# Gate and up of a gated feed-forward by seven block products, with a moved vector load, two interleaved projections and another last norm

## The edit

Gate and up. One chunk of gate and up together is a product of a 2 × 2 block matrix (two halves of the inner dimension by gate and up) with another one (two halves of the inner dimension by two halves of the tokens). Before it is made of eight block products; now of seven, with sums of blocks formed beforehand and sums of products afterwards. Each block product is 4 slices × 3 terms = 12 matmuls of 272 columns. The weight blocks are A11, A21 (gate) and A12, A22 (up), the sums S1 to S4, and X1 to X4 are the sums on the tokens' side.

```diff
+PARTS = ["A11", "S1", "S2", "A12", "S3", "A22", "S4"]
+PART_OF = {1: "A11", 2: "A12", 3: "S4", 4: "A22", 5: "S1", 6: "S2", 7: "S3"}
+def products():
+    out = [(1, 0)]
+    for c in range(FC):
+        out += [(5, c), (6, c), (2, c), (7, c)] + [(1, c + 1)] * (c + 1 < FC) + [(4, c), (3, c)]
+    return {x: n + 1 for n, x in enumerate(out)}, out
...
+            for c in range(3, FC):
+                eng.wait_ge(*product_done(2, c - 2))
+                load_gate(c)
+                eng.wait_ge(*product_done(4, c - 2))
+                load_up(c)
...
+            def weight_sum(c, q):
+                x, y, op = {1: ("A21", "A22", ALU.add), 2: ("S1", "A11", ALU.subtract), 3: ("A11", "A21", ALU.subtract), 4: ("A12", "S2", ALU.subtract)}[q]
...
+                tt(w_half(c, f"S{q}", w_set), w_half(c, x, w_set), w_half(c, y, w_set), op).then_inc(S["weights_summed"], 1)
+            def half_low(c, part):
+                eng.wait_ge(*past("half_high", half_count(c, part)))
...
+                tt(w_half_lo(c, part), w_half(c, part, w_set), f32(w_half_hi(c, part)), ALU.subtract).then_inc(S["half_split"], 1)
...
+            def c12(c):
+                eng.wait_ge(*product_done(3, c))
+                tt(sil[:, c % 2, HT:TT], bank(bank_c[c % 2])[:, 0:HT], kept[1], ALU.add).then_inc(S["c_made"], 1)
...
+                tt(sil[:, c % 2, :], sil[:, c % 2, :], rs, ALU.mult).then_inc(S["gate_scaled"], 1)
+            def middle(c):
...
+                tt(mid[:, c, 0:HT], bank(bank_a[c % 2])[:, 0:HT], sil[:, c % 2, 0:HT], ALU.mult)
+                tt(mid[:, c, HT:TT], mid[:, c, HT:TT], sil[:, c % 2, HT:TT], ALU.mult).then_inc(S["mid_new"], 1)
...
+                if c == 1:
+                    eng.wait_ge(*past("root_done", 1))
+                    link(eng.reciprocal(rs, rt))
```

The start. Nine small transfers move from ScalarE's queue to SP's, behind the input and ahead of the first slabs, and all ten copies of the turned input are VectorE's (before, seven, and three ScalarE's). The first two projections are interleaved slice by slice:

```diff
+            eng.dma_start(log_dt[:, :], a["ssm_log_dt"].rearrange("l (j g) -> (l j) g", g=2)).then_inc(S["rows_in"], 16)
...
+            def first_two():
+                names = EARLY[0:2]
+                for k in range(KC):
+                    eng.wait_ge(S["normed"], k + 1)
+                    for name in names:
...
+                        for h in range(2):
...
+                            ins = three_terms(pair[pair_of[name]][0:m, h, 0:HT], w_hi, w_lo, u_hi0[:, k, cols], uT_r[:, k, cols], k == 0, k == KC - 1)
```

The last norm. ScalarE squares each finished slice, GpSimd adds the squares up, ten small products with ones give the sums per token; VectorE multiplies each slice by the last norm's weights before it is turned back, and the scaling by the root's reciprocal is shared (tiles 0, 2 and 4 VectorE's, 1 and 3 ScalarE's):

```diff
+                eng.tensor_scalar(yT[:, c, :], hT[:, c, :], vec[:, 112 + c:113 + c], None, ALU.mult).then_inc(S["y_new"], 1)
...
+            for t in Y_DVE:
...
+                eng.tensor_scalar(ytok[t][0:n, :], whole(t % 4)[0:n, :], small[0:n, 85 + t:86 + t], None, ALU.mult).then_inc(S["y_made"], 1)
```

More of the change, by code:

```diff
@@ L151, in plan_gemms @@
         group(("wo", c), plain_steps(slab("wo", c), KC))
-    for c in range(FC):
-        for kind in ("gate", "up"):
-            group((kind, c), plain_steps(slab(kind, c), KC))
-            if (kind, c) == ("gate", 0):
-                group(("norm", 1), None)
     for m in range(KC):
@@ L459, in x_bank @@
         def x_bank(q):
[L461 removed]
+            return bank(q % 4)
         def x_home(q):
@@ L801, in _ @@
                     split(n)
-                if n in add_at:
-                    add_square(*add_at[n])
+                for at_n, k in add_at.get(n, ()):
+                    add_square(at_n, k)
+                if n == len(slabs) - 1:
+                    for k in range(KC - HI_RING, KC - 1):
+                        add_square(3, k)
         def tile_of(m):
@@ L1196, in _ @@
                 if c:
-                    mid_part(c - 1)
-                    high_after(("up", c - 1))
-                high_after(name)
-            mid_part(FC - 1)
-            high_after(("up", FC - 1))
+                    silu(c - 1)
+                keep(c, 1, 6, bank_a[s])
+                if more:
+                    for part in ("S1", "S2", "A12", "S3"):
+                        half_high(c + 1, part)
+                else:
+                    for m in range(4):
+                        mid_part(m)
@@ new lines, in _ @@
+                keep(c, 2, 7, bank_a[s])
+                if more:
+                    half_high(c + 1, "A22")
+                    half_high(c + 1, "S4")
+                    keep(c + 1, 0, 1, bank_a[1 - s])
+                else:
+                    for m in range(4, 12):
+                        mid_part(m)
+                if c == 0:
+                    for h in range(2):
+                        eng.wait_ge(*past("norm_sum", 1))
+                        ins = eng.activation(rt[:, h * HT:(h + 1) * HT], bank(norm_banks[h])[:, 0:HT], ACT.Sqrt, bias=eps_t[:, :], scale=1.0 / D)
+                    ins.then_inc(S["root_done"], 1)
@@ L1203, in down_parts @@
+            first = split_index[step_slab("wo", KC - 1)] + 1
+            eng.wait_ge(*product_done(3, FC - 2))
+            weights_high(first)
+            silu(FC - 1)
+            for m in range(12, 16):
+                mid_part(m)
+            weights_high(first + 1)
+            for m in range(16, FC):
+                mid_part(m)
+            weights_high(first + 2)
             def down_parts(k):
@@ L1212, in _, with last_square @@
             root(2, rt)
+            def last_square(k):
+                eng.wait_ge(S["h_new"], k + 1)
+                square(3, k)
             for c in range(KC):
@@ L1740, in _ @@
+            for m in range(4, 8):
+                mid_low(m)
+            c12(FC - 1)
+            for m in range(8, 12):
+                mid_low(m)
+            middle(FC - 1)
+            for m in range(12, FC):
+                mid_low(m)
             for c in range(KC):
                 eng.wait_ge(*done(("down", c)))
-                eng.tensor_tensor(halves(hT[:, c, :]), halves(hT[:, c, :]), both(pair_of[("down", c)]), ALU.add).then_inc(taken[pair_of[("down", c)]], 1)
+                if c:
+                    eng.wait_ge(S["u_new"], 2 * KC + c)
+                eng.tensor_tensor(halves(rt), both(pair_of[("down", c)]), halves(rs), ALU.mult).then_inc(taken[pair_of[("down", c)]], 1)
@@ L1939, in _ @@
                 rows = P if s < 4 else NS
-                ins = eng.matmul(whole(1)[:, s * P:s * P + rows], ones[0:rows, :], rs_diag[0:rows, s, 0:rows], start=True, stop=True)
+                ins = eng.matmul(whole(3)[:, s * P:s * P + rows], ones[0:rows, :], rs_diag[0:rows, s, 0:rows], start=True, stop=True)
             ins.then_inc(S["rs_spread"], 1)
@@ new lines, in _ @@
+            for n, (i, c) in enumerate(product_list):
+                product(i, c)
+                if (i, c) == (4, 0):
+                    eng.wait_ge(S["sq_added"], KC - 1)
+                    eng.wait_ge(*out_of(("wo", KC - 1)))
+                    for h in range(2):
+                        ins = eng.matmul(bank(norm_banks[h])[:, 0:HT], ones, sq_sum[:, h * HT:(h + 1) * HT], start=True, stop=True)
+                    ins.then_inc(S["norm_sum"], 1)
+            eng.wait_ge(S["mid_new"], FC - 1)
```

442 lines of the change are left out of this document (344 added, 98 removed).

## The program it belongs to

```python
def layer_front(h, lw):
    z = rmsnorm(h, lw['attn_norm']) @ lw['w_in']
    ...
def layer_back(h, outs, ng, so, mg, p_l, lw):
    ...
    h = h + (mg[:, :, 0] * a + mg[:, :, 1] * s) @ lw['w_o']
    f = rmsnorm(h, lw['ffn_norm'])
    h = h + (jax.nn.silu(f @ lw['w_ffn_gate']) * (f @ lw['w_ffn_up'])) @ lw['w_ffn_down']
    g = jax.nn.sigmoid(rmsnorm(h, lw['ple_norm']) @ lw['w_ple_gate'])
    return h + g * (p_l @ lw['w_ple'])
...
    y_prompt = rmsnorm(hp, final_norm)
    y_sample = rmsnorm(hs, final_norm)
```

## Baseline

| | us |
|---|---|
| three runs | 1109.92, 1114.2, 1116.05 |
| median | 1114.2 |
| the profiled execution | 1115.03 |
| its span | 1113.2 |
| wo's first addition to the first feed-forward matmul | 589.16 to 631.27 |
| feed-forward, to the first down matmul | 631.27 to 899.57 |

### One profiled run, no edit

How to read it: one execution, slowest core, us unless ns; L and a number is a source line. 1 busy time by engine, 2 the same in 40 slices (tenths; PEclk the granted TensorE clock), 3 DMA queues, 4 the chain that set the end, 5 groups by cost and what they waited for, 6 DMA issues and landing times.

```text
span 1113.2 us, 20077 instructions
## 1 busy us (share of the span) xinstructions
PE 1066.8 (96%) x8625; PEld 1015.8 (91%) x8625; DVE 471.7 (42%) x975; ACT 405.5 (36%) x702; POOL 345.9 (31%) x169
## 2 busy tenths in 40 slices
PE   5999999999999999988999999999999999999996
PEld 4899999998999966656899999999999999999995
DVE  4996886104432247753673243322322320110544
ACT  5456322344222267855323332222223222222313
POOL 2542322331000010021435524334334444544320
PEclk9899999998999999999999999999999999999998
DMA  9543273867238015156623322332323322332402
GB/s 234 125 107 97 77 231 89 255 189 238 87 72 103 1 44 221 49 167 215 195 79 93 89 83 80 92 94 78 95 80 92 90 78 81 93 93 82 132 20 81
DMA packets 164707, 125.23 MB, mean 112 GB/s; under 512 B 21195, under 2 KB 153771, under 8 KB 162828
## 3 DMA queue, kind: packets, MB, share of 16 engines
q1 hardware_dynamic: 160696, 106.92, 35.0%
q0 software_dynamic: 3456, 16.78, 4.4%
q10 hardware_dynamic: 468, 0.27, 0.1%
HBM read 110.18 MB, written 15.69 MB: 113 GB/s over the span
## 4 chain that ended last, share of the span: by engine, by line
PE 84%; DVE 4%; ACT 3%; issue 3%; POOL 2%; DMA 2%; SPq 1%; ACTq 1%; DVEq 0%; POOLq 0%
PE pair L1810 20%; PE pair L1812 20%; PE pair L1811 19%; PE pair L1992 3%; PE pair L1993 3%; PE pair L1994 3%; PE pair L1817 3%; PE pair L2138 2%; POOL ring_r L743 2%; PE pair L2115 1%; PE pair L2125 1%; DMA ring<-in_w_in 1%; PE pair L1987 1%; DVE arena L1240 1%; SPq L611 1%
## 5 line engine op out<-in xcount | busy, mean ns | idle before, releaser
L743 POOL TENSOR_TENSOR ring_r<-ring,ring_r 128x1024 fp32r<-128x1024 f32 (+2 forms) x123 | 293.5, 2395 | 491.5 <-ACT ring_r L852 489.0
L1811 PE MATMUL pair<-uT_r,ring_r 128*128 128x272 f32 (+1 forms) x1328 | 383.9, 289 | 0.0
L1810 PE MATMUL pair<-arena_r,ring_r 128*128 128x272 f32 (+1 forms) x1008 | 297.0, 295 | 5.4 <-DVE uT_r L1240 3.3
L1812 PE MATMUL pair<-arena_r,ring_r 128*128 128x272 f32 (+1 forms) x1008 | 294.0, 292 | 0.0
L1810 PE MATMUL pair<-zT_r,ring_r 128*128 128x272 f32 x928 | 270.5, 292 | 0.0
L1812 PE MATMUL pair<-zT_r,ring_r 128*128 128x272 f32 x928 | 268.5, 289 | 0.0
L1811 PEld LDWEIGHTS pair<-uT_r,ring_r 128*128 128x128 f32 (+1 forms) x1328 | 250.8, 189 | 0.7
L1810 PEld LDWEIGHTS pair<-arena_r,ring_r 128*128 128x128 f32 (+1 forms) x1008 | 190.8, 189 | 7.8 <-DVE uT_r L1240 4.2
L1812 PEld LDWEIGHTS pair<-arena_r,ring_r 128*128 128x128 f32 (+1 forms) x1008 | 190.7, 189 | 0.4
L1810 PEld LDWEIGHTS pair<-zT_r,ring_r 128*128 128x128 f32 x928 | 174.7, 188 | 0.4
L1812 PEld LDWEIGHTS pair<-zT_r,ring_r 128*128 128x128 f32 x928 | 174.6, 188 | 0.0
(11 more groups left out here) (332 smaller groups left out, 1377.8 us busy)
## 6 DMA issues: line engine op xcount, KB each, us to landing
ring<-in_w_in SPq DMA_DIRECT2D x26, 512.0 KB, 4.2
ring<-in_w_ffn_gate SPq DMA_DIRECT2D x22, 512.0 KB, 3.8
ring<-in_w_ffn_up SPq DMA_DIRECT2D x22, 512.0 KB, 3.8
ring<-in_w_ffn_down SPq DMA_DIRECT2D x16, 512.0 KB, 4.0
gate_spill<-arena SPq DMA_DIRECT2D x16, 272.0 KB, 5.1
ring<-in_w_o SPq DMA_DIRECT2D x8, 512.0 KB, 4.0
ring<-in_w_ple_gate SPq DMA_DIRECT2D x8, 512.0 KB, 4.0
arena<-gate_spill SPq DMA_DIRECT2D x2, 1904.0 KB, 13.2
```

What stands on the lines that cost most here:

```text
L743: eng.tensor_tensor(ring_r[:, n % RING, 0:slab_size(n)], ring[:, n % RING, 0:slab_size(n)], hi, ALU.subtract).then_inc(S["slab_split"], 1)
L1810: eng.matmul(out, w_hi, x_hi(k)[:, cols], start=n == 0, stop=False)
L1811: eng.matmul(out, w_hi, x_lo(k)[:, cols], start=False, stop=False)
L1812: ins = eng.matmul(out, w_lo, x_hi(k)[:, cols], start=False, stop=n == len(steps) - 1)
```

## On the chip

New time over old: 0.9829, so faster.

The changed kernel takes 1093.4 us (median of four runs, 1092.34 to 1095.52), the kernel before 1113.59 beside it: a ratio of 0.9829, with a 95% interval from 0.9803 to 0.9854. That is 20 us or 1.7% faster; 1093 was forecast. The profiled execution took 1092.62, its span is 1090.8. The sum came out almost exactly, but four of its terms did not: the waits at the edges of the stage and the start came out better than forecast, the clock and the end worse. The terms are what there is to learn from.

The account below looks back on a forecast made before the run. TensorE, busy 96% of the span and never pausing in the feed-forward part, was taken as the bound. Feed-forward −19.1, clock +2.5, start −2 and tail −3.1 gave −21.7 on 1115.03: 1093.3, stated as 1093, range 1082 to 1105.

Parts of the forecast that it names:

- The seven products: Feed-forward gate and up: 84 matmuls per chunk instead of 96, 264 fewer in all, −33.3 us, with turns of 10.59 us.
- the rival in which it sets the turn: Steady feed-forward turns: VectorE, not TensorE, bounds them at 10.9 to 11.1 us; +6 to +10.5 us, 1101; chance 0.18.
- the starved turn: Feed-forward rival: one long TensorE idle stretch per turn brings half clock, turns of 12.3 us; +34, 1127; chance 0.05.
- the late up slab: Feed-forward rival: up weights land after 6 us instead of 3.8, turns of 11.4 us; +16, 1109; chance 0.04.
- The edges: TensorE waits left uncovered where the feed-forward stage begins, in its first turn and where it ends: 15.4 us.
- the entry: After the last wo chunk: VectorE is late, so the second product waits 3.8 us, the third 2.3, a later one 0.5; +6.6.
- turn 1: First feed-forward chunk: the norm's root, reciprocal and following steps outlast the matmuls between; +3.0 us (2 to 4).
- the exit: Before the first down matmul: the first down slab's copy and split come late; +5.8 us (4.5 to 7).
- The clock: TensorE drops to half clock after the new long waits, one and a half drops counted; +2.5 us (0 to 5).
- The start: First projections: interleaved, the second fills the first's waits on VectorE, so the third starts earlier; −2 us (−5 to +1).
- The end: Last norm: squares made beforehand replace five serial rounds of square, root and scaling; −3.1 us (−2.3 to −3.9).
- Down: Down chunks: one more 544-wide VectorE instruction each (+0.76 us) hides under 132 matmuls; 0 (to +0.5).

## Review

### Why the prediction was right, and where it was not

**The seven products.** Right, by the mechanism forecast: turns of 10.55 for 10.59 (in this order the matmuls start 0.1255 us apart, before 0.1261), so the 264 matmuls fewer are worth their 33.3 us and about 1 more. VectorE takes 9.4 of it, 9.8 forecast; the rival in which it sets the turn is out by 0.6 us of room at the least (one more instruction per turn costs nothing). ScalarE and the transfers cost nothing, as forecast; the rivals of the starved turn and of the late up slab did not occur.

**The edges.** Named rightly, each at its place and with its releaser, but too dear: idle 3.8 for 6.6 at the entry, 1.3 for 3.0 in turn 1, 5.4 for 5.8 at the exit; 10.5 us for 15.4. From matmul start to matmul start these waits, with the norm's products, cost 12.6. At the entry the second product waited 3.3 for 3.8, but the third 0.5 for 2.3; why the third was ready so much sooner stays open.

**The clock.** Right in kind, too cheap: 2.5 was forecast. TensorE ran at half speed from 630.37 to 639.13 and from 874.03 to 878.2. There matmuls start 0.227 us apart instead of 0.126, so 35 of them lost 3.6 us in the stage and 18 lost 1.9 behind it, 5.5 together. (So half clock costs 0.44 of its time, not half: the 3.4 us of the earlier trace rows are 1.5 lost, where the prediction has 1.7.) With it the stage adds up: 1852 × 0.1255 + 12.6 + 3.6 = 248.6, measured 248.61, the norm's four products counted in; and the 1.9 behind the exit are the +1.93 of down. So edges and clock together were 17.9 forecast and 18.1 measured: one too dear, the other too cheap; that they meet is luck.

**The start.** 2 forecast, 3.8 at the third projection, and by another mechanism: the step that failed is "Interleaved, the second fills the waits". TensorE's longest wait there, the 1.80 at 36.97 of the earlier trace rows, came from a split that held VectorE up at 33.40, and in the changed order no split stands beside those low parts: 2.5 us of the 3.8. The other 1.3, and a further 2 us up to wo in a stretch whose instructions the change leaves alone, are within what executions differ by there.

**The end.** The step that failed in sign: −3.1 forecast, +0.97 measured (+0.4 to +1.8 against the old end in the same kernel). "ten small products, a root whose table is already loaded, and a reciprocal, by about 1103.2" is 4.6 us after the last multiplication began; it was 6.1 (1075.19 to 1081.32). The ten products took 2.5 us, with GpSimd's last sum holding the last addition to 1.37. And the sum took the transposes as if at full clock, where 32 take 3.68 (so in the run with the old end); while the small products ran the clock fell to 0.50, and 32 took 6.54, so that two of VectorE's three scalings waited for them:

```profile
1081.13 0.19 DVE L2062 RECIPROCAL small<-small 128x5 f32<-128x5 f32 x1 [3.28 <-ACT small L1401]
1081.35 1.28 DVE L2067 TENSOR_SCALAR arena<-pair,small 128x1024 f32<-128x1024 f32 x1
1084.31 1.28 DVE L2067 TENSOR_SCALAR arena<-pair,small 128x1024 f32<-128x1024 f32 x1 [1.67 <-PE pair L2711]
1087.17 1.27 DVE L2067 TENSOR_SCALAR arena<-pair,small 32x1024 f32<-32x1024 f32 x1 [1.58 <-PE pair L2711]
...
1080.59:1087.13 6.54, 6.54 (x34) 5.97 (x32) 2.75 (x3) 2.63 (x4) 0.00 (x0) 0.55 0.50 205
```

The clock is not the whole of it. In the run with one more instruction per turn, whose end is the same, the half clock lasted some 3 us, and the last scaling began 10.3 us after the last multiplication, sooner than with the old end (10.7). It still took 14.8 to the end, for 14.3. For its first output left after 7.3 us and the old end's after 6.4, and the others can follow no faster than 1.3 us apart. The prediction's sum has no term for how fast the outputs can leave; it puts the same 2.7 us behind the last scaling as before. The five serial rounds that it set out to save were 1.39 us each, next to these 1.3.

**Down.** The extra instruction per chunk cost nothing: from the first of down's sums to the last it is 116.53 in both kernels.

Against the forecast the start to the first wo addition gave 3.9 more, feed-forward and down together 1.2 more, the end cost 4.1 more and the last gate 0.2: 0.7 better in sum, which is −22.4 instead of −21.7. That the total came out to 1 us is luck: its errors cancelled, and some 3 us of the start are within what executions differ by. What carried it is the one large term, and that one was taken from a row. Of the signs, TensorE's full turns and the three idle places came true; VectorE's share of a turn was 89% and not near 95%, and the first down matmul stood at 874.03, ahead of the 878 to 883.

### What to carry to other kernels

Where TensorE is busy in every window of a stage, fewer matmuls are worth their full price, as long as the engine that takes over their work has room; measure that room with one idle instruction more per turn, as here. Look then at the ends of the stage: copying and splitting the next stage's first weights is a chain over two engines, and it is best done before VectorE begins a long row on SBUF operands that can hold GpSimd's part of it up. At the end of a kernel, first see what the outputs need: where they leave nearly as fast as they can, a chain that sends the last one sooner gains nothing if it sends the first one later.

### What the runs showed of the hardware

- GpSimd and VectorE hold each other up over SBUF operands in both directions: four low parts took 6.99 instead of 2.63 beside splits, and a split of 1.84 did not end before VectorE's row did, 7.6 us after it began. VectorE's eight additions in wo, which read PSUM, took 0.71 to 0.72 each, beside GpSimd's square sums too.
- The granted clock is not a function of one wait alone. After 3.27 and 0.52 us of waits at the entry TensorE ran at half speed for 8.8 us while full of work; after 4.89 at the exit for 4.2; and with waits of 1.4 and 1.9 at the same place one run kept 1.00 and another had 0.84.
- Ten products of two columns each, without a pause between them, were followed by half speed for the transposes (1.00 until 1079, 0.50 from 1080 on). That the products bring it about is not shown: with the old end, which lacks them, the clock fell to 0.50 too, 8 to 10 us after the last multiplication.
- The outputs' four transfers of 512 KB each landed 2.6 to 2.8 us after their issue when issued 1.1 us or more apart, and 1.3 us behind one another when all were issued within 1.7 us, at 393 GB/s.
